# The entries of the sub-layers: a halved first weight block, products with the rounded input first, six fillers instead of eleven

### Which function is being tuned?

```python
def rmsnorm(x, g):
    return x * lax.rsqrt(jnp.mean(x * x, axis=-1, keepdims=True) + RMS_EPS) * g

def swiglu(x, wg, wu, wd):
    return (jax.nn.silu(x @ wg) * (x @ wu)) @ wd

for l in range(DEPTH):
    h = swiglu(rmsnorm(x, ffn1_pre_g[l]), ffn1_wg[l], ffn1_wu[l], ffn1_wd[l])
    x = x + 0.5 * rmsnorm(h, ffn1_post_g[l])
    m = token_mix(rmsnorm(x, mix_pre_g[l]), ...)     # projection, RWKV-7, RG-LRU, HGRN2, merge
    x = x + rmsnorm(m, mix_post_g[l])
    h = swiglu(rmsnorm(x, ffn2_pre_g[l]), ffn2_wg[l], ffn2_wu[l], ffn2_wd[l])
    x = x + 0.5 * rmsnorm(h, ffn2_post_g[l])
```

### Which lines change?

- The first block lands in two halves, between the pieces of x; each half is rounded and subtracted by itself, between the pieces of the input.
- VectorE no longer waits for all of x before its first input.
- TensorE runs nine constant products as soon as the constants are there.
- At each entry the products with `uh` (high and low weights) of a group of tiles come first and wait for `uh` alone; the products with `ul` follow. The sum of squares of a group comes one group later by number, behind the same tiles as before.
- `keep_busy(11)` becomes `keep_busy(6)`.

```diff
@@ sync
-            for j in range(4):
+            def load_x(j):
                 sp.dma_start(x[:, 2 * j:2 * j + 2, :], xT[:, 2 * j:2 * j + 2, :]).then_inc(x_loaded[j], 16)
+            load_x(0)
+            sp.dma_start(raw[0][:, 0:1024], wstream[0, :, 0:1024]).then_inc(first_half, 16)
+            load_x(1)
+            sp.dma_start(raw[0][:, 1024:2048], wstream[0, :, 1024:2048]).then_inc(w_loaded[0], 16)
+            load_x(2)
+            load_x(3)
...
-                    for s in range(2):
-                        load(0, 0, 0, s)
+                    load(0, 0, 0, 1)
@@ tensor
             pe.wait_ge(S["ones_loaded"], 16)
+            for _ in range(9):
+                pe.matmul(mx[:, 2, 0:2 * P], ident, cst[:, 0:2 * P], start=True, stop=True)
...
-                for k in range(2):
-                    u_wait(l, 1, k)
+                for j, ks in enumerate([(0,), (1,), (2, 3), (4, 5), (6, 7)]):
+                    high_wait(l, 1, ks[0])
                     for h in range(H_A):
-                        product(mx[:, h, 0:T], h, k, 0, (uh, ul), k == 0, False)
-                pre_sum(l, 2, 0)
-                for j in range(1, 4):
-                    u_wait(l, 1, 2 * j)
+                        for k in ks:
+                            for i, w in enumerate(split_half(h)):
+                                pe.matmul(mx[:, h, 0:T], w[:, k, 0:P], uh[:, k, :], start=k == 0 and i == 0, stop=False,
+                                          skip_group_check=True)
+                    u_wait(l, 1, ks[0])
                     for h in range(H_A):
-                        for k in (2 * j, 2 * j + 1):
-                            m = product(mx[:, h, 0:T], h, k, 0, (uh, ul), False, k == KD - 1)
-                        if j == 3:
+                        for k in ks:
+                            m = pe.matmul(mx[:, h, 0:T], split_half(h)[0][:, k, 0:P], ul[:, k, :], start=False,
+                                          stop=k == KD - 1, skip_group_check=True)
+                        if j == 4:
                             m.then_inc(S["half_done"], 1)
-                    pre_sum(l, 2, j)
+                    if j:
+                        pre_sum(l, 2, j - 1)
...
-                keep_busy(11)
+                keep_busy(6)
+            def high_wait(l, n, k):
+                if k == 0:
+                    pe.wait_ge(S["uh_first"], l * 3 + (n + 1))
+                else:
+                    pe.wait_ge(S["uh_ready"], l * 12 + (4 * n + k // 2 + 1))
...
+                for j, ks in enumerate([(0,), (1,), (2, 3), (4, 5), (6, 7)]) if norm else ():
+                    if first_block and ks[0] == 4:
+                        pe.wait_ge(S["lo_ready"], 3)
+                    high_wait(*norm, ks[0])
+                    for c in range(2):
+                        for k in ks:
+                            for i, w in enumerate((wh, wl)):
+                                pe.matmul(dps[:, 2 * half + c, 0:T], w[:, k, c * P:(c + 1) * P], hi[:, k, :],
+                                          start=k == 0 and i == 0, stop=False, skip_group_check=True)
+                    u_wait(*norm, ks[0])
+                    for c in range(2):
+                        for k in ks:
+                            m = pe.matmul(dps[:, 2 * half + c, 0:T], wh[:, k, c * P:(c + 1) * P], lo_[:, k, :],
+                                          start=False, stop=k == kt - 1, skip_group_check=True)
+                    if j == 4:
+                        m.then_inc(S["block_done"], 1)
+                    if j:
+                        pre_sum(norm[0], 2 * norm[1], j - 1)
...
-                    split_in(0, s)
+                    if l == f == s == 0:
+                        pe.wait_ge(first_half, HALF_LOW)
+                    else:
+                        split_in(0, s)
@@ scalar
                         high_input(0, "ffn1_pre_g", j)
-                    split_hi(0, 0, 0, 0, 0)
-                    for j in range(4):
+                        if j == 0:
+                            act.wait_ge(first_half, HALF_LOADED)
+                            fn(whi[0][:, 0:1024], raw[0][:, 0:1024], ACT.Copy).then_inc(first_half, 1)
+                        elif j == 1:
+                            act.wait_ge(w_loaded[0], 16)
+                            fn(whi[0][:, 1024:2048], raw[0][:, 1024:2048], ACT.Copy).then_inc(S["hi_ready"], 1)
                         square(j)
@@ vector
-            for j in range(4):
-                dve.wait_ge(x_loaded[j], 16)
-            fence()
...
                         low_input(0, 0, "ffn1_pre_g", j)
-                    split_lo(0, 0, 0, 0, 0)
+                        if j < 2:
+                            part = slice(1024 * j, 1024 * j + 1024)
+                            dve.wait_ge(*((S["hi_ready"], 1) if j else (first_half, HALF_HIGH)))
+                            tt(wlo[0][:, part], raw[0][:, part], whi[0][:, part].bitcast(F32), ALU.subtract)\
+                                .then_inc(S["lo_ready"] if j else first_half, 1)
```

More of the change, by code:

```diff
@@ L345, in trunk @@
         NORM_TABLES = 6
+        first_half = sem("first_half")
+        HALF_LOADED, HALF_HIGH, HALF_LOW = 16, 17, 18
         x_loaded = [sem(f"x_loaded{j}") for j in range(4)]
@@ L704, in u_wait, with split_tiles @@
                     pe.wait_ge(S["u_ready"], l * 12 + (4 * n + k // 2 + 1))
-            def split_tiles(s, kt, hi, lo_, half, first=True, last=True, k0=0, norm=None, ends=None):
+            def split_tiles(s, kt, hi, lo_, half, first=True, last=True, k0=0, norm=None, ends=None, first_block=False):
                 wh, wl = (v[s][:, 0:kt * 256].rearrange("p (k n) -> p k n", k=kt) for v in (whi, wlo))
[L709 to L715, removed]
+                order = [(c, k) for c in range(2) for k in range(kt)]
+                for j, ks in enumerate([(0,), (1,), (2, 3), (4, 5), (6, 7)]) if norm else ():
[16 more added lines that the diff above has]
+                        pre_sum(norm[0], 2 * norm[1], j - 1)
+                for c, k in order if not norm else ():
                     if ends and c == 1 and k == 0:
@@ L727, in split_tiles @@
                         m.then_inc(S["first_done"], 1)
-                    if norm and c == 1 and k == 2 * j + 1:
-                        pre_sum(norm[0], 2 * norm[1], j)
             def ffn(l, b, q, f):
@@ L736, in ffn @@
                 for s in range(2):
-                    split_in(0, s)
+                    if l == f == s == 0:
+                        pe.wait_ge(first_half, HALF_LOW)
+                    else:
+                        split_in(0, s)
                     pair_wait(l, q // 2, s)
-                    split_tiles(s, KD, uh[:, :, :], ul[:, :, :], s, norm=None if s else (l, 2 * f))
+                    split_tiles(s, KD, uh[:, :, :], ul[:, :, :], s, norm=None if s else (l, 2 * f), first_block=l == f == s == 0)
                 with pe.Fori(1, KF // 2) as i:
```

### What did one profiled run look like?

The page is one execution under the profiler, slowest core; times in us unless marked ns, Lnnn a source line. Parts: engine busy times, 40 slices in busy tenths (PEclk is TensorE's granted clock), DMA queues, the critical chain, the costliest instruction groups (busy, mean ns, idle before and its releaser), DMA issues.

```text
span 1974.7 us, 37130 instructions
## 1 busy us (share of the span) xinstructions
PE 1930.9 (98%) x15544; PEld 1740.6 (88%) x15544; DVE 1209.5 (61%) x1969; ACT 770.8 (39%) x943; POOL 84.5 (4%) x164
## 2 busy tenths in 40 slices
PE   6999999999999999999999999999999999999998
PEld 6999988777677899999999999977776778999998
DVE  4776467666357666564377754866664666666644
ACT  4444354332432344333354444533324323543332
POOL 1111000000000000000011110000000000000000
PEclk9999999999999999999999999999999999999999
DMA  6887542444332443444458874334444234334442
GB/s 233 309 300 279 180 168 93 141 141 141 121 139 99 153 147 107 160 143 166 157 205 292 306 271 176 112 115 141 141 141 152 94 125 161 129 128 149 149 165 97
DMA packets 60846, 327.07 MB, mean 166 GB/s; under 512 B 7248, under 2 KB 7440, under 8 KB 34480
## 3 DMA queue, kind: packets, MB, share of 16 engines
q1 hardware_dynamic: 43200, 262.98, 37.7%
q0 software_dynamic: 17520, 62.27, 9.0%
HBM read 290.87 MB, written 34.36 MB: 165 GB/s over the span
## 4 chain that ended last, share of the span: by engine, by line
PE 93%; DVE 3%; ACT 1%; DVEq 1%; DMA 1%; issue 1%; SPq 0%; ACTq 0%
PE dps L721 46%; PE dps L625 11%; PE dps L575 11%; PE dps L660 9%; PE mx L776 6%; PE mx L974 2%; PE mx L677 1%; PE dps L648 1%; DMA raw<-in_wstream 1%; PE mx L1006 1%; PE mx L575 1%; DVEq L1605 1%; DVE ho L1508 1%; PE mx L798 0%; DVE ov L1511 0%
## 5 line engine op out<-in xcount | busy, mean ns | idle before, releaser
L1110 ACT ACTIVATE whi<-raw 128x2048 fp32r<-128x2048 f32 (+1 forms) x147 | 269.7, 1835 | 488.7 <-PE dps L721 471.9
L721 PE MATMUL dps<-uh,whi 128*128 128x320 f32 x1408 | 430.6, 306 | 16.2 <-DVE wlo L1505 14.9
L1505 DVE TENSOR_TENSOR wlo<-raw,whi 128x2048 fp32r<-128x2048 f32 x136 | 311.8, 2292 | 212.3 <-ACT whi L1110 207.3
L721 PE MATMUL dps<-uh,wlo 128*128 128x320 f32 x1408 | 434.3, 308 | 0.0
L721 PE MATMUL dps<-ul,whi 128*128 128x320 f32 x1408 | 433.0, 308 | 0.0
L721 PEld LDWEIGHTS dps<-uh,whi 128*128 128x128 f32 x1408 | 265.0, 188 | 19.9 <-issue 15.0
L721 PEld LDWEIGHTS dps<-uh,wlo 128*128 128x128 f32 x1408 | 264.9, 188 | 0.0
L721 PEld LDWEIGHTS dps<-ul,whi 128*128 128x128 f32 x1408 | 264.1, 188 | 0.7 <-issue 0.2
L625 PE MATMUL dps<-u,raw 128*128 128x320 f32 x768 | 233.2, 440 | 0.0
L721 PE MATMUL dps<-hfh,whi 128*128 128x320 f32 x704 | 220.4, 313 | 0.0
L721 PE MATMUL dps<-hfh,wlo 128*128 128x320 f32 x704 | 217.6, 309 | 0.0
(11 more groups left out here) (300 smaller groups left out, 3007.1 us busy)
## 6 DMA issues: line engine op xcount, KB each, us to landing
raw<-in_wstream SPq DMA_DIRECT2D x198, 1024.0 KB, 4.8
u<-in_wstream POOLq DMA_DIRECT2D x44, 512.0 KB, 7.1
split_store<-wha POOLq DMA_DIRECT2D x44, 512.0 KB, 7.7
raw<-in_wstream SPq DMA_DIRECT2D x44, 512.0 KB, 3.8
parts<-split_store SPq DMA_DIRECT2D x44, 512.0 KB, 4.9
hs<-in_st_hgrn POOLq DMA_DIRECT2D x8, 512.0 KB, 3.6
out_o_hgrn<-hs POOLq DMA_DIRECT2D x8, 512.0 KB, 2.9
out_yT<-x SPq DMA_DIRECT2D x2, 1280.0 KB, 4.5
```

Of the source, the lines that this page charges most:

```text
L721: m = pe.matmul(dps[:, 2 * half + c, 0:T], w[:, k, c * P:(c + 1) * P], v[:, k0 + k, :], start=first and k == 0 and i == 0, stop=last and k ...
L1110: return nc.scalar.activation(out, in_, f, **kw)
L1505: return nc.vector.tensor_tensor(out, a, b, op)
```

### How fast was the old version?

| what | value |
|---|---|
| median of 3 executions | 1979.3 us (1976.52 to 1982.66) |
| the profiled execution | 1976.45 us, its span 1974.7 us |
| TensorE (PE) busy | 1930.9 us, 98% |
| VectorE (DVE) busy | 1209.5 us, 61% |
| ScalarE (ACT) busy | 770.8 us, 39% |
| DMA | 327.07 MB, mean 166 GB/s |
| share of the chain that ended last | PE 93%, DVE 3% |

### What happened to the run time?

Faster: a run takes 0.6% less time than it did.

The changed kernel takes 1968.86 us (median of 4 executions, 1968.08 to 1969.29) against 1980.93 us of the kernel before (median of 4, 1976.52 to 1982.66). The ratio is 0.994, 95% interval 0.9926 to 0.9954: 12.1 us by the medians, 9 to 15 us by the interval. The execution traced after took 1969.29 us, the longest of its four, and the one traced before 1976.45 us, which is the fast end of that kernel's spread, so the two traces differ by only 7.2 us. Where the other 5 us come from is a question for the experiments.

A forecast was written before the change was run, and what follows sets the result against it. TensorE, busy 98% of the span, was taken to bound the kernel at both places that change. Start 5, constant products 0.5 and entries 6.9 sum to 12.4 us (0.6%), giving 1967 us, between 1961 and 1975.

The forecast's parts named there:

- The start, 5 us forecast: Kernel start: low inputs begin near 7.6 us, TensorE starts near 9.9 us instead of 14.85, some 5 us earlier.
- The constant products, 0.5 us forecast: Kernel start: nine constant products ahead may shorten the first twelve products' 3.54 us (later ones take 1.74); counted 0.5 us.
- The entries, 1.4 us each forecast: Five later entries: after the last low input only four products and sums remain; 1.4 us less each, 6.9 us.
- The fillers: Entries: six instead of eleven end near 257 instead of 259 us, so rounded-input products can run before the low input.
- The rival: Entries: fewer fillers drop TensorE to lower speed, 7.2 us each, five times 36 us, about 2003 us; slower given 0.05.
- The end, nothing forecast: Very end of the kernel: the five fillers saved lie beside the last outputs and bring nothing.

### Why was the prediction right, and which of its terms were not?

I forecast 1967 us from a gain of 12.4 us, and 1968.86 us was measured, 12.1 us less than before. The direction and the range were right. That the total agrees so well is luck: one term was too small by 2 us, one too large by 3, and some 2 us of the measured difference are no effect of the change.

**Main cause.** The gain comes first of all from the start of the kernel. Its first block's work ended 7.69 us earlier (29.11 to 21.42 us): 5.03 us because the first product no longer waits for the whole block and all of x, and 2.66 us because TensorE was at full speed when it came. With the new start alone the kernel took 1972.31 us against 1979.1. The five later entries brought 3.86 us.

**The start, 5 us forecast: right.** The sum was VectorE's idle time taken away, two low inputs (0.95 us) and half a subtraction (1.15 us), ending near 9.8 us; the trace has 0.92 and 1.15 us, ending at 9.78, and the first product at 9.82. The terms came from rows of the same operations, halved, and the chain of one engine carried them. The halves of the block came early enough, as the forecast had required.

**The constant products, 0.5 us forecast: four to five times too small.** The step that failed was to count only 0.5 us "since some 2 us of idleness follow them". It fails in two ways. Most of the nine products ran at the lower speed, so that they lasted from 2.97 to 9.74 us and left no gap. And where a gap did follow, it cost nothing that shows: in a traced execution with eleven fillers instead of six behind each sub-layer they ended at 8.69 us, TensorE idled for 1.46 us, and its first block took 11.60 us as without the gap. Without the nine products the first twelve products took 3.53 us instead of 2.02, the first block ended 2.26 us later, and the kernel took 1970.94 us. The Trainium skill, page "TensorE: Matmul & The Clock Gate", section "What's actually happening", says that the engine's default state is throttled and that activity releases it; the spacing of the first products agrees, 0.27 us without the constant products ahead and 0.145 with them.

**The entries, 1.4 us each forecast: too large.** I took the last low input as the moment that counts and let only four products and two sums follow it. That would need TensorE to have finished the eight products with the rounded input by then. It had not: in the first mixer the last rounded input is there at 259.40 us and the last low input at 260.44, and the eight products start at 259.45 and take 1.19 us. A group of twelve products and two sums takes TensorE 2.83 us, and the groups of inputs also come 2.83 us apart, so TensorE can only keep the head start that it has at the second group. That head start is the wait for one low input and its hand-over, 1.06 us at the mixers. I had read a mixer's entry only and multiplied by five. At the feed-forward parts VectorE's subtraction for the second block came next: before the change it ended only 0.54 us ahead of the product that needs it, and so these three entries won 0.49 to 0.63 us. Sum 3.86 instead of 6.9 us.

**The fillers: right that fewer do not cost speed at the entries.** The rival, that TensorE would fall to its lower speed there, did not come true: products at the entries follow each other at about 0.145 us after six fillers. With eleven the kernel took 1970.12 us, and each mixer entry was 0.42 us longer. Most of the entries' gain is the order of the products.

**The end, nothing forecast: right as far as the traces tell.** It took 15.2 us after the change, and 15.2 to 15.8 in three executions of the kernel before.

**What was missing altogether: a clock that falls on its own.** Late in each mixer of the changed kernel TensorE's granted clock was at 0.50 for a few us, which cost 1.7 us each, 3.4 us. The kernel before has the same falls in some executions and not in others: 1976.01 us with none, 1979.17 us with two. Taking them out of both sides leaves 1976.0 to 1976.5 us before and 1969.29 - 3.4 = 1965.9 us after, 10.1 to 10.6 us. Executions of the same mean granted clock (0.998) say the same: 1978.72 us before and 1968.29 us after, 10.4 us. That is the change's own effect. The rest of the measured 12.1 us fits more falls in the kernel before: 8 of 15 timed executions of it had a mean granted clock of 0.996 or less, the changed kernel's four 0.997 or 0.998. The clocks of the four executions behind 1980.93 us are not on record, so this last step is inferred.

**What stays open.** The start and the entries add up to 11.55 us, the traces without falls and without the end to 10.2 (7.2 + 3.4 - 0.4). The 1.4 us between are lost bit by bit in the two mixers ahead of the falls (8.72 to 8.01 us of lead in the first, 8.62 to 7.94 in the second); no run isolates their cause. Nor does a run show why a fall comes at one place and not at another.

### What carries over to other kernels?

A first product deserves the shortest chain to it that can be built: land and split only the piece that it needs, and let the engine that multiplies run on constants ahead of it; here the two were worth 5.0 and 2.3 to 2.7 us, and a gap of 1.46 us between the constants and the piece cost nothing that shows. Where inputs and products of a pipeline have the same period, starting each group earlier wins the head start once per entry and no more, so count the period, and look at each kind of entry, before multiplying a saving. Before comparing two traces, look at the mean granted clock of both and of more than one execution: here a kernel whose executions spread by 6 us lent some 2 us of that to the change.

### What was not expected of the hardware?

- The granted clock fell to 0.50 where the rows show TensorE without idle time: 6.00 of 6.00 us busy in the windows at 656 and 1632 us, behind sixteen products of 8 columns. Other falls came in the mixers too, where products of 8 to 128 columns alternate with wide ones; the one at 1300 us in the execution of 1979.17 us came behind 2 us with 1.14 us busy. In the traced executions there were none, two, three or four, each stretch costing 1.7 us or, in the kernel without the nine products, twice 3.4. The page "TensorE: Matmul & The Clock Gate" of the Trainium skill, section "What's actually happening", puts the lower level down to idleness or a cold start. The fall at 1300 us fits that; those at 656 and 1632 us do not by the rows, but the ends of products are modelled there, and the sixteen narrow ones start 0.12 us apart, nearly as far as products of 320 columns (0.145 us). What TensorE did inside them is not shown.
- At the start the profile's granted clock reads 1.00 (14.80 to 20.50 us before the change), while products of 320 columns follow each other at 0.27 us there and at 0.145 us later. The spacing shows the lower speed; that column did not.
- A pass of 256 columns of a constant product took 6.77 / 18 = 0.38 us on average at the start (0.43 us at the lower speed, 0.22 us in the last five) and 4.75 / 22 = 0.22 us behind a sub-layer.
